# Expert rows fetched in quarters and turned by VectorE instead of TensorE

## The chip, the cores and the metric

The kernel runs on one core of a Trainium2 chip. Times are device microseconds (us) of that core from the first to the last instruction. TensorE multiplies matrices, VectorE and ScalarE work on tiles, GpSimd here issues the indirect transfers, SyncE issues the weight loads. All transfers run on the core's 16 DMA engines.

## The reference

A sequence of 256 tokens of width 1024 goes through two layers, each a mixer (mLSTM, latent attention, spatial gating) and a mixture of experts, and then through a last attention block. Only the expert stage is touched. It is, cut to what matters:

```python
h = rms_norm(x, ffn_norm)                      # (256, 1024), gain per feature
# coarse top-1 over 4 groups, then top-2 of its 8 experts: two (expert, weight) per token
def expert_block(rows, rw, e):                 # the tokens that chose expert e
    xi = h[rows]
    g = silu(xi @ w1[e]) * (xi @ w3[e])        # w1, w3: (1024, 256)
    return (g @ w2[e]) * rw[:, None]           # w2: (256, 1024), added into the token's row
x = x + sum over the 32 experts
```

Everything is float32. Each expert has 3 MB of weights, 32 experts make 100.7 MB a layer, and all of them are read.

## The kernel before, in words

The 32 experts of a layer are handled two at a time, in 16 pairs. A pair has 128 slots, 64 for each of its experts; a slot holds a token or nothing. 256 tokens choose 512 experts, so on average 32 slots of a pair are filled. A branch of its own, which runs only if an expert has more than 64 tokens, is not taken here.

**Weights.** SyncE (`load_pair`, L589) fills a ring of six slots of 2 MB. A pair takes three: the first and the second half of w1 and w3 (`UP_LO`, `UP_HI`: four transfers of 512 KB each) and w2 (`DOWN`: two of 1 MB). Even pairs use slots 2, 3, 4, odd pairs 5, 0, 1, so two pairs fit. SyncE waits, in order, until TensorE has given a slot back (`freed`), then issues. Pairs 0 and 1 are loaded during the mixer, as its slots come free; the next layer's mixer weights follow the last pair in the same queue.

**Rows.** At the start of the expert stage x is stored to HBM (`x_store`, L825 and L831). `route` (VectorE) finds for each slot its token, or 256 for none; TensorE's `by_slot` writes a table of 128 slots by 16 pairs into bank 7, and `set_rows` (L2130) makes row numbers of it, capped so that slot 0 always has a row. `fetch` (GpSimd, L839) issues for each pair one indirect transfer: partition s of `x_rows` receives the 4 KB row of slot s, and slots with no token are skipped by a bounds check. Pair 0's rows are gathered without it, by products with a one-hot matrix (L1400), and scaled by ScalarE (L1919). Two buffers of `x_rows` alternate.

**Products of a pair**, in TensorE's order (`expert_pair`, L915): 32 up products (L935) into bank 5; four turns of the next pair's rows (`gather(0)`, L875) into bank 4; the combine of the pair before for columns 0 to 511 (L886), which adds its rows into the sums by a one-hot matrix in three bfloat16 parts; two turns of the hidden rows into bank 7 (L952); the combine for columns 512 to 1023; 16 down products (L964) into banks 5 and 6; four more turns (`gather(1)`) into bank 4. Slot `UP_LO` is given back at the start of the second half of the up products, `UP_HI` at the first turn, `DOWN` at the fifth.

**The other engines in a pair.** ScalarE: SiLU (L1687), then two copies of the down banks (L1694). VectorE: the slot's one-hot row (L2018), hidden = silu times the other half (L2046), `gain_half(0)` (L2037: bank 4 times the norm weight into `xg`), the copy of the turned hidden rows (L2052), the splitting of the down rows (L2025, L2028, L2031), and between these `gain_half(1)`. Each engine takes its instructions in this order; waits are on counters (semaphores).

**Layout.** Feature d = 8 p + k lies on partition p of `xg[:, :, k, :]`, so a turn for one k reads every eighth element of the fetched rows.

Of the kernel before, what the change touches and what calls it, by code (L numbers as in the profile page):

```python
# [21 lines left out]
P = 128  # L22
# [18 lines left out]
NO_TOKEN = 256.0  # L41
FFN_AT = 11
# [5 lines left out]
          if h * M_DIM < 128 * (c + 1) and 128 * c < (h + 1) * M_DIM]  # L48
# [19 lines left out]
                ("zeros", 2 * P), ("token", NT), ("row_limit", 1), ("piece", 6)]  # L68
# [69 lines left out]
def constant_table():  # L138
# [18 lines left out]
        "row_limit": np.where(p == 0, SEQ - 1.0, NO_TOKEN),  # L157
# [42 lines left out]
def program(nc, io, out, mixer=True, second=True):  # L200
    with ExitStack() as ctx:
# [86 lines left out]
        rows_at = nxt(PAIRS).bitcast(I32)  # L288
        over_rows_at = nxt(OVER_PAIRS).bitcast(I32)
# [231 lines left out]
        LAYER_ROWS = [16 * (PAIRS // 2 - 1), 16 * (PAIRS // 2)]  # L521
# [6 lines left out]
        rows_known = sem("rows_known")  # L528
        stored = sem("stored")

        PAIR_SEMS = ("turn_done", "gathered", "xg_ready", "up_done", "silu_ready",
# [38 lines left out]
        store_row = x_store.rearrange("(t p) d -> p t d", p=P)  # L570

# [4 lines left out]
        def _(sp):  # L576
# [60 lines left out]
            for l in range(DEPTH):  # L637
# [26 lines left out]
                with sp.If(n_over > 0):  # L664
# [9 lines left out]
                    sp.wait_ge(extra_sums[l], OVER_PAIRS + 1)  # L674
# [54 lines left out]
        def _(pool):  # L729
# [26 lines left out]
            last_row = pool.to_reg(SEQ - 1)  # L756
# [6 lines left out]
            for l in range(DEPTH):  # L763
# [81 lines left out]
                for pair in range(1, PAIRS):  # L845
                    if pair >= 2:

                        pool.wait_ge(main["gathered"], 2 * (l * PAIRS + pair - 1))
                    fetch(pair, rows_at, rows_landed[pair % 2])
                pool.wait_ge(over_ready, l + 1)  # L850
                n_over = pool.value_load(overint[0:1, l, CELLS_OVER:CELLS_OVER + 1], min_val=0, max_val=2)
                with pool.If(n_over > 0):
                    pool.wait_ge(main["gathered"], 2 * (l + 1) * PAIRS)
                    pool.wait_ge(extra_slots[l], OVER_PAIRS + 1)
                    for pair in range(OVER_PAIRS):
                        if pair >= 2:
                            pool.wait_ge(extra[l]["gathered"], 2 * (pair - 1))
                        fetch(pair, over_rows_at, extra_rows[l])
                        pool.wait_ge(extra_rows[l], 16 * (pair + 1))
# [10 lines left out]
        def _(pe):  # L870
            def gather(half, buf, S, dst, release=None):

                for i in range(4):
                    k = 4 * half + i
                    ins = pe.transpose(dst[:, i * P:(i + 1) * P],  # L875
                                       x_rows[:, buf, :].rearrange("p (i k) -> p k i", k=KD)[:, k, :], ident)
                    if release is not None and i == 0:

                        ins.then_inc(release, 1)
                ins.then_inc(S["gathered"], 1)  # L880

# [18 lines left out]
            def close_banks(l):  # L900

                q = (l + 1) * PAIRS - 1
                for t in range(NT):
                    for n in range(2):
# [4 lines left out]
                        if t == 0 and n == 0:  # L909

                            ins.then_inc(freed[DOWN[1]], 1)
                        else:
                            ins.then_inc(acc_done, 2 if t == 0 else 1)

            def expert_pair(par, q, S, land, free, lands, fetched, rows, more=True, within_up=None):  # L915

                ahead = par == 0 or more

                pe.wait_ge(S["y_ready"], 2 * q + 1)
# [440 lines left out]
            for l in range(DEPTH):  # L1366
# [29 lines left out]
                pe.wait_ge(hots_ready, 2 * l + 1)  # L1396
                for half in range(2):
# [6 lines left out]
                    ins.then_inc(main["gathered"], 1)  # L1404
                    if half == 0:
                        pe.wait_ge(hots_ready, 2 * l + 2)
# [14 lines left out]
                def fetch_count(j, par):  # L1421

                    return 16 * j + (l * LAYER_ROWS[1 - par] + 16)

                for par in range(2):
                    expert_pair(par, q0 + par, main, landed, freed, land_count(0), fetch_count(0, par), rows_landed,
                                within_up=gates_by_slot if par == 0 else None)
                with pe.Fori(1, last) as j:
                    for par in range(2):
                        expert_pair(par, 2 * j + (q0 + par), main, landed, freed, land_count(j), fetch_count(j, par),  # L1430
                                    rows_landed)
                for par in range(2):
                    if par:
                        pe.wait_ge(over_ready, l + 1)
                        n_over = pe.value_load(overint[0:1, l, CELLS_OVER:CELLS_OVER + 1], min_val=0, max_val=2)
                    expert_pair(par, 2 * last + (q0 + par), main, landed, freed, land_count(last),
                                fetch_count(last, par), rows_landed, more=False)

                close_banks(l)
                with pe.If(n_over > 0):  # L1440
# [12 lines left out]
                    pe.wait_ge(extra_rows[l], 16)  # L1453
                    for half in range(2):
                        gather(half, 0, S, bank[4 + 2 * half])
# [1318 lines left out]
```

## Time and profile before

| | |
|---|---|
| median of 3 runs | 1051.01 us (1050.06 to 1054.14) |
| profiled execution, span | 1051.5 us, and nothing around it |
| expert stage of layer 1, of layer 2 | about 157.6 to 396 us, about 550 to 791 us |
| TensorE busy | 1031.5 us, 98% |
| VectorE, ScalarE, GpSimd busy | 397.2, 279.3, 97.9 us |
| HBM read | 286.99 MB |

The page of a profile gives busy times, a picture of the span in 40 slices (26.3 us each) with the bytes that were moved, the DMA queues, the chain of work that ended last, and the costliest groups of instructions by line. Tables of stretches and timelines are asked from the trace; PE is TensorE, PEld its weight loads, DVE VectorE, ACT ScalarE, POOL GpSimd, SP SyncE. A busy TensorE says only that products lay back to back, not what they waited on before that.

### The profile page before, as it was taken

What the parts mean: (1) busy time and instruction counts of PE and PEld (TensorE: products, weight loads), DVE (VectorE), ACT (ScalarE), POOL (GpSimd) and SP (SyncE); (2) the same over time, 40 slices, a digit from 0 to 9 for tenths busy, and PEclk for the clock granted to TensorE, in tenths of its full rate; (3) what the DMA queues carried; (4) which work ended last, traced back from release to release, by engine and by line L of the source; (5) the groups of instructions that cost most, each with busy time, mean ns of one, the idle gap of its engine ahead of it and who ended that gap; (6) DMA issues with size and microseconds to landing.
All of it is one profiled execution on the core that took longest, in us unless ns stands there. A gap on an engine that the chain in (4) does not pass through costs nothing.

```text
span 1051.5 us, 12900 instructions
## 1 busy us (share of the span) xinstructions
PE 1031.5 (98%) x4599; PEld 535.9 (51%) x4599; DVE 397.2 (38%) x970; ACT 279.3 (27%) x540; POOL 97.9 (9%) x144
## 2 busy tenths in 40 slices
PE   8999999999999999999999999999999999999998
PEld 4787654333333434777654333333334756855443
DVE  2362343443344441452343444344431221445221
ACT  4355331111111113354341111111112004565200
POOL 1320221000000002210220000000000200000000
PEclk9999999999999999999999999999999999999999
DMA  8646258999999997245258999999979626842000
GB/s 294 223 147 253 80 200 307 411 411 413 412 411 411 414 368 241 74 176 225 81 201 324 412 411 413 413 411 412 414 300 368 253 29 148 324 161 80 0 1 40
DMA packets 95325, 280.44 MB, mean 267 GB/s; under 512 B 15957, under 2 KB 29699, under 8 KB 86960
## 3 DMA queue, kind: packets, MB, share of 16 engines
q1 hardware_dynamic: 90208, 273.27, 68.5%
q0 software_dynamic: 5072, 6.56, 1.8%
q8 instruction: 29, 0.48, 0.2%
q14 instruction: 16, 0.13, 0.0%
HBM read 286.99 MB, written 4.72 MB: 277 GB/s over the span
## 4 chain that ended last, share of the span: by engine, by line
PE 88%; SPq 7%; DMA 2%; ACT 1%; issue 1%; DVE 1%; DVEq 0%; ACTq 0%
PE bank L935 17%; PE bank L1523 11%; PE bank L964 9%; PE bank L1051 9%; PE bank L886 6%; SPq L598 5%; PE bank L1254 5%; PE bank L1066 4%; PE bank L875 3%; PE bank L1501 3%; PE bank L1672 3%; PE bank L1541 3%; PE bank L1657 3%; DMA ring<-in_w 2%; SPq L604 1%
## 5 line engine op out<-in xcount | busy, mean ns | idle before, releaser
L935 PE MATMUL bank<-ring,arena 128*64 128x512 f32 x1024 | 228.5, 596 | 1.5 <-DMA ring<-in_w 1.5
L935 PEld LDWEIGHTS bank<-ring,arena 128*64 128x64 f32 x1024 | 71.1, 137 | 132.8 <-issue 124.1
L964 PE MATMUL bank<-ring,arena 128*64 128x512 f32 x512 | 116.9, 598 | 0.0
L1523 PE MATMUL bank<-ring,xfT 128*128 128x512 f32 x256 | 113.4, 596 | 0.0
L1051 PE MATMUL bank<-ring,xfT 128*128 128x384 f32 (+2 forms) x256 | 96.1, 526 | 2.5 <-DMA ring<-in_w_in 2.5
L886 PE MATMUL bank<-arena 128*128 128x512 bf16 x384 | 93.3, 379 | 0.0
L1694 ACT ACTIVATE arena<-bank 128x512 bf16<-128x512 f32 (+1 forms) x64 | 38.2, 597 | 190.4 <-PE bank L964 190.4
L2025 DVE TENSOR_TENSOR arena<-bank,arena 128x512 f32<-128x512 f32 x60 | 41.5, 691 | 119.4 <-ACT arena L1694 119.4
L1523 PEld LDWEIGHTS bank<-ring,xfT 128*128 128x128 f32 x256 | 47.4, 190 | 55.5 <-issue 55.0
L964 PEld LDWEIGHTS bank<-ring,arena 128*64 128x64 f32 x512 | 33.9, 136 | 68.4 <-issue 68.4
L1051 PEld LDWEIGHTS bank<-ring,xfT 128*128 128x128 f32 x256 | 47.7, 192 | 40.0 <-issue 26.6
L1687 ACT ACTIVATE arena<-bank,arena 128x256 f32<-128x256 f32 x32 | 15.2, 475 | 198.6 <-PE bank L935 198.5
L839 POOL DMA_INDIRECT arena<-x_store,arena x30 | 30.7, 1024 | 370.8 <-PE bank L875 355.3
L2046 DVE SCALAR_TENSOR_TENSOR arena<-arena,bank 128x256 f32<-128x256 f32 x32 | 15.4, 480 | 113.2 <-ACT arena L1687 113.2
L1254 PE MATMUL bank<-ring,xfT 128*128 128x512 f32 x128 | 57.4, 596 | 0.0
L875 PEld LDWEIGHTS bank<-consts,arena 128*128 128x128 f32 x240 | 31.3, 195 | 48.7 <-issue 48.7
L886 PEld LDWEIGHTS bank<-arena 128*128 128x128 bf16 x384 | 37.8, 99 | 32.5 <-issue 1.6
L1066 PE MATMUL bank<-xfT,ring 128*128 128x256 f32 x192 | 43.0, 380 | 0.0
L875 PE MATMUL bank<-consts,arena 128*128 128x128 f32 x240 | 42.7, 300 | 0.0
L2037 DVE TENSOR_TENSOR arena<-bank,row_gain 128x512 f32<-128x512 f32 x60 | 41.2, 687 | 3.5
L1066 PEld LDWEIGHTS bank<-xfT,ring 128*128 128x128 f32 x192 | 36.2, 190 | 5.3
L2031 DVE TENSOR_TENSOR arena<-arena 128x512 bf16<-128x512 f32 x60 | 38.5, 682 | 0.0
(383 smaller groups left out, 1161.6 us busy)
## 6 DMA issues: line engine op xcount, KB each, us to landing
ring<-in_w SPq DMA_DIRECT2D x256, 512.0 KB
ring<-in_w SPq DMA_DIRECT2D x64, 1024.0 KB, 12.7
ring<-in_w_in SPq DMA_DIRECT2D x14, 2048.0 KB, 19.8
ring<-in_w_in SPq DMA_DIRECT2D x8, 1536.0 KB, 13.9
ring<-in_w_out SPq DMA_DIRECT2D x6, 2048.0 KB
x_store<-x POOLq DMA_DIRECT2D x4, 512.0 KB, 6.1
ring<-in_w_up_moba SPq DMA_DIRECT2D x1, 2048.0 KB
ring<-in_w_up_sb SPq DMA_DIRECT2D x1, 2048.0 KB
```

Source lines behind the costliest of these rows:

```text
L598: sp.dma_start(up_view(s)[:, i, w].rearrange("p k f -> p (k f)"), src)\
L875: ins = pe.transpose(dst[:, i * P:(i + 1) * P], x_rows[:, buf, :].rearrange("p (i k) -> p k i", k=KD)[:, k, :], ident)
L886: ins = pe.matmul(bank[2 * t + n][:, :], onehotT[:, par, t * P:(t + 1) * P], y_parts[:, par, i, n, :], start=False, stop=False, skip_group ...
L935: ins = pe.matmul(bank[5][CELL * e:CELL * (e + 1), :], xg[:, par, 4 * h + k, at:at + CELL], view[:, e, :, k, :], start=(h == 0 and k == 0) ...
L964: ins = pe.matmul(bank[5 + n][CELL * e:CELL * (e + 1), :], turned[:, par, c, CELL * e:CELL * (e + 1)], down_view(s)[:, e, c, n * HALF:(n + ...
L1051: ins = pe.matmul(dst[:, 0:w], xfT[:, k, t * P:(t + 1) * P], unit_view(u, w)[:, k, :], start=(k == 0), stop=(k == KD - 1))
L1066: ins = pe.matmul(dst[:, at:at + SEQ], unit_view(u, M_WIDTH)[:, k, c * P:(c + 1) * P], xfT[:, k, :], start=(k == 0), stop=(k == KD - 1))
L1254: ins = pe.matmul(bank[plan[name][0]][:, :], xfT[:, k, t * P:(t + 1) * P], unit_view(n, HALF)[:, k, :], start=(first and k == ks[0]), stop ...
L1523: ins = pe.matmul(dst[:, :], xfT[:, k, t * P:(t + 1) * P], w[:, k, :], start=(k == 0), stop=(k == KD - 1))
L2025: dve.tensor_tensor(y_rest[:, n, :], bank[5 + n][:, :], y_parts[:, par, 0, n, :], ALU.subtract)\
L2031: dve.tensor_tensor(y_parts[:, par, 2, n, :], y_rest[:, n, :], y_parts[:, par, 1, n, :], ALU.subtract).then_inc(S["low_ready"], 1)
L2037: dve.tensor_tensor(xg[:, par, 4 * half:4 * half + 4, :], src[:, :].rearrange("p (k s) -> p k s", k=4), row_gain_in[:, 4 * half:4 * half + ...
```

## The change

Each row of x in HBM is read as four quarters of 1 KB. For a pair, four indirect transfers g = 0..3 are issued; transfer g brings to partition 32 q + i quarter q of the row of slot 32 g + i. One VectorE instruction that transposes in blocks of 32x32 then puts all 128x1024 values where TensorE's eight turns and VectorE's two multiplications put them, without the norm weight; ScalarE multiplies it on, in place, in eight instructions. Bank 4 is free of turns, so the down products go to banks 4 and 6. The row numbers now differ per partition and quarter: VectorE spreads the table by slot group (`group_rows`), TensorE multiplies it with a one-hot of the lane (`spread_rows`), and VectorE adds the quarter (`set_rows`).

```diff
@@ gpsimd, fetch
-                    pool.indirect_dma_start(x_rows[:, pair % 2, :], None, x_store,
-                                            bass.IndirectOffsetOnAxis(at[:, pair:pair + 1], 0),
-                                            bounds_check=last_row, oob_is_err=False).then_inc(land, 16)
+                    for g in range(P // SLOTS):
+                        n = g * (at.shape[-1] // QUARTERS) + pair
+                        w = D // QUARTERS
+                        pool.indirect_dma_start(x_rows[:, pair % 2, g * w:(g + 1) * w], None, store_quarter,
+                                                bass.IndirectOffsetOnAxis(at[:, n:n + 1], 0),
+                                                bounds_check=last_quarter, oob_is_err=False).then_inc(land, 16)
...
-                        pool.wait_ge(main["gathered"], 2 * (l * PAIRS + pair - 1))
+                    elif pair > 2:
+                        pool.wait_ge(main["rows_turned"], l * (PAIRS - 1) + pair - 2)
@@ tensor, expert_pair
-                pe.wait_ge(S["y_ready"], 2 * q + 1)
...
-                if ahead:
-
-                    pe.wait_ge(rows[1 - par], fetched)
-                    gather(0, 1 - par, S, bank[4], free[UP_HI[par]])
 
                 pe.wait_ge(S["low_ready"], 2 * q + 1)
-                combine(1 - par, 0, None if ahead else free[UP_HI[par]])
+                combine(1 - par, 0, free[UP_HI[par]])
...
-                            ins = pe.matmul(bank[5 + n][CELL * e:CELL * (e + 1), :],
+                            ins = pe.matmul(bank[DOWN_BANKS[n]][CELL * e:CELL * (e + 1), :],
...
-                if ahead:
-                    pe.wait_ge(S["xg_ready"], 2 * q + 3)
-                    gather(1, 1 - par, S, bank[4], free[s])
+
+            def spread_rows(dst, n, signal):
+
+                pe.matmul(dst[:, 0:P // SLOTS * n], slot_lane.rearrange("p q i -> p (q i)"), token_rows[:, :, 0:n], start=True, stop=True)\
+                  .then_inc(signal, 1)
@@ tensor, behind the gather of pair 0
+                pe.wait_ge(hots_ready, 3 * l + 3)
+                spread_rows(bank[7][:, 2 * P:], PAIRS, tables_made)
@@ scalar
+            def gain_rows_turned(par, q, S, turns):
+
+                act.wait_ge(S["rows_turned"], turns)
+                for half in range(2):
+                    for i in range(4):
+                        k = 4 * half + i
+                        ins = act.activation(xg[:, par, k, :], xg[:, par, k, :], ACT.Copy, scale=row_gain_in[:, k:k + 1])
+                    ins.then_inc(S["xg_ready"], 1)
...
                 act.activation(silu[:, par, :], bank[5][:, 0:DE], ACT.Silu, scale=tables[:, par, 2, 0:1])\
                    .then_inc(S["silu_ready"], 1)
+                if not last:
+                    gain_rows_turned(1 - par, q + 1, S, turns)
...
+                    if n == 1:
+                        act.nop().then_inc(free[DOWN[par]], 1)
@@ vector, expert_pair
-                gain_half(1, q + 1, S, bank[4], 1 - par)
...
+            def turn_fetched(par, S, land, count):
+
+                dve.wait_ge(land, count)
+                dve.transpose(xg[:, par, :, :].rearrange("p k (g i) -> p g k i", i=SLOTS),
+                              x_rows[:, par, :].rearrange("p (g r k) -> p g k r", g=P // SLOTS, k=KD))\
+                   .then_inc(S["rows_turned"], 1)
...
-                    gain_half(0, q + 1, S, bank[4], 1 - par)
+                    turn_fetched(1 - par, S, land, count)
@@ vector, route
-                set_rows(rows_at, bank[7][:, P:P + PAIRS])
...
+                group_rows(bank[7][:, P:P + PAIRS]).then_inc(hots_ready, 1)
...
+                dve.wait_ge(tables_made, 3 * l + 2)
+                set_rows(rows_at, bank[7][:, 2 * P:2 * P + QUARTERS * PAIRS]).then_inc(rows_known, 1)
...
+            def group_rows(src):
+
+                groups, n = P // SLOTS, src.shape[-1]
+                return dve.scalar_tensor_tensor(token_rows[:, :, 0:n], src.unsqueeze(1).broadcast_to([P, groups, n]),
+                                                float(QUARTERS), const["slot_group"].unsqueeze(2)
+                                                .broadcast_to([P, groups, n]), ALU.mult, ALU.mult)
...
-                dve.tensor_scalar(at, src, NO_TOKEN, const["row_limit"], ALU.add, ALU.min).then_inc(rows_known, 1)
+                return dve.tensor_scalar(at, src, const["row_base"], const["row_limit"], ALU.add, ALU.min)
```

Not shown: the counters' new numbers, the same edits in the branch that is not taken, the constants, and `slot_lane`, one 128x128 comparison of VectorE in the mixer.

## Rows read from the trace of the kernel before

**Rows 1.** The page: TensorE's busy time, and GB/s in 40 slices of the span

```profile
PE 1031.5 (98%) x4599; PEld 535.9 (51%) x4599; DVE 397.2 (38%) x970; ACT 279.3 (27%) x540; POOL 97.9 (9%) x144
...
GB/s 294 223 147 253 80 200 307 411 411 413 412 411 411 414 368 241 74 176 225 81 201 324 412 411 413 413 411 412 414 300 368 253 29 148 324 161 80 0 1 40
```

**Rows 2.** The page: the chain that ended last, by line

```profile
PE bank L935 17%; PE bank L1523 11%; PE bank L964 9%; PE bank L1051 9%; PE bank L886 6%; SPq L598 5%; PE bank L1254 5%; PE bank L1066 4%; PE bank L875 3%; PE bank L1501 3%; PE bank L1672 3%; PE bank L1541 3%; PE bank L1657 3%; DMA ring<-in_w 2%; SPq L604 1%
```

**Rows 3.** Stretches: start:end, length, busy per engine, PEclk, DMA share, GB/s

```profile
172.00:352.00 180.00, 180.00 (x860) 70.10 (x858) 76.11 (x150) 28.32 (x43) 13.18 (x13) 1.00 1.02 411
352.00:379.00 27.00, 27.00 (x130) 10.45 (x126) 13.71 (x41) 3.21 (x6) 0.00 (x0) 1.00 1.03 413
565.00:745.00 180.00, 180.00 (x860) 70.08 (x860) 76.13 (x150) 28.27 (x43) 13.19 (x13) 1.00 1.02 411
745.00:762.00 17.00, 15.67 (x76) 5.84 (x74) 7.36 (x20) 1.67 (x3) 0.00 (x0) 1.00 1.03 413
```

**Rows 4.** TensorE's timeline late in layer 1: start, duration, line, operation

```profile
349.47 7.09 PE L935 MATMUL bank<-ring,arena 128*64 128x512 f32 x32
356.49 0.72 PE L875 MATMUL bank<-consts,arena 128*128 128x128 f32 x4
357.05 1.46 PE L886 MATMUL bank<-arena 128*128 128x512 bf16 x6
...
363.54 0.71 PE L875 MATMUL bank<-consts,arena 128*128 128x128 f32 x4
364.18 7.09 PE L935 MATMUL bank<-ring,arena 128*64 128x512 f32 x32
...
379.05 7.26 PE L935 MATMUL bank<-ring,arena 128*64 128x512 f32 x32
```

**Rows 5.** The same at the end of layer 2: idle time before, and its releaser

```profile
746.02 3.65 PE L935 MATMUL bank<-ring,arena 128*64 128x512 f32 x16 [0.44 <-DMA ring<-in_w]
...
761.83 3.65 PE L935 MATMUL bank<-ring,arena 128*64 128x512 f32 x16 [0.89 <-DMA ring<-in_w]
...
776.93 3.65 PE L935 MATMUL bank<-ring,arena 128*64 128x512 f32 x16 [0.19 <-DMA ring<-in_w]
```

**Rows 6.** Stretches: the DMA's drain behind layer 2's experts

```profile
775.00:780.00 5.00, 4.81 (x26) 1.35 (x21) 1.71 (x5) 0.00 (x0) 0.00 (x0) 1.00 0.41 165
```

**Rows 7.** GpSimd's DMA queue, 172 to 352 us, then 565 to 745: packets, MB, share

```profile
q0 software_dynamic: 1728, 1.19, 2.1%
...
q0 software_dynamic: 1728, 1.75, 2.8%
```

**Rows 8.** Timeline of all engines as layer 1's experts begin, 155 to 173 us

```profile
155.56 1.14 ACT L1919 ACTIVATE arena<-bank,row_gain 128x128 f32<-128x128 f32 x4 [3.15 <-PE bank L1400]
155.83 0.23 DVE L2130 TENSOR_SCALAR arena<-bank,consts 128x16 int32<-128x16 f32 x1 [0.34 <-PE bank L1388]
...
157.88 1.17 POOL L839 DMA_INDIRECT arena<-x_store,arena  x1 [7.78 <-DMA x_store<-x]
...
162.32 5.61 SPq L598 DMA_DIRECT2D ring<-in_w  x8
...
165.35 0.72 PE L875 MATMUL bank<-consts,arena 128*128 128x128 f32 x4
...
166.36 0.68 DVE L2037 TENSOR_TENSOR arena<-bank,row_gain 128x512 f32<-128x512 f32 x1
...
167.62 0.42 DVE L2052 COPY arena<-bank 128x256 f32<-128x256 f32 x1 [0.58 <-PE bank L952]
168.81 3.65 PE L964 MATMUL bank<-ring,arena 128*64 128x512 f32 x16
...
172.81 0.81 SPq L604 DMA_DIRECT2D ring<-in_w  x2
```

**Rows 9.** The instructions of L839, the indirect fetches

```profile
DMA to landing us min/median/max: 3.2/7.0/8.4
```

**Rows 10.** ScalarE's groups by shape: a walk over x, eight floats apart

```profile
L1892 ACT ACTIVATE arena<-x 128x1024 f32<-128x1024 f32 x2 | 4.1, 2040 | 0.0
```

More of the change, by code:

```diff
@@ L41 @@
 NO_TOKEN = 256.0
+QUARTERS, SLOTS = 4, 32
+DOWN_BANKS = (4, 6)
 FFN_AT = 11
@@ L870, in _ @@
         def _(pe):
[L871 to L880, printed above, removed]
             def combine(par, n, release=None):
@@ L908, in close_banks, with expert_pair @@
                                         start=False, stop=True, skip_group_check=True)
-                        if t == 0 and n == 0:
-                            ins.then_inc(freed[DOWN[1]], 1)
-                        else:
+                        if (t, n) != (0, 0):
                             ins.then_inc(acc_done, 2 if t == 0 else 1)
-            def expert_pair(par, q, S, land, free, lands, fetched, rows, more=True, within_up=None):
-                ahead = par == 0 or more
-                pe.wait_ge(S["y_ready"], 2 * q + 1)
+            def expert_pair(par, q, S, land, free, lands, within_up=None):
                 for h, s in ((0, UP_LO[par]), (1, UP_HI[par])):
@@ L1429, in _ @@
                     for par in range(2):
-                        expert_pair(par, 2 * j + (q0 + par), main, landed, freed, land_count(j), fetch_count(j, par),
-                                    rows_landed)
+                        expert_pair(par, 2 * j + (q0 + par), main, landed, freed, land_count(j))
                 for par in range(2):
@@ L1435, in _ @@
                         n_over = pe.value_load(overint[0:1, l, CELLS_OVER:CELLS_OVER + 1], min_val=0, max_val=2)
-                    expert_pair(par, 2 * last + (q0 + par), main, landed, freed, land_count(last),
-                                fetch_count(last, par), rows_landed, more=False)
+                    expert_pair(par, 2 * last + (q0 + par), main, landed, freed, land_count(last))
                 close_banks(l)
@@ L1452, in _ @@
                         ins.then_inc(extra_sums[l], 1)
-                    pe.wait_ge(extra_rows[l], 16)
-                    for half in range(2):
-                        gather(half, 0, S, bank[4 + 2 * half])
+                    pe.wait_ge(extra_slots[l], OVER_PAIRS + 1)
+                    spread_rows(bank[6][:, P:], OVER_PAIRS, extra_sums[l])
                     with pe.Fori(0, n_over) as j:
@@ L1683, in _, with expert_pair @@
             step = Chain(act, act_step)
-            def expert_pair(par, q, S, last=False):
+            def gain_rows_turned(par, q, S, turns):
[5 more added lines that the diff above has]
+                    ins.then_inc(S["xg_ready"], 1)
+            def expert_pair(par, q, S, turns, free, last=False):
                 act.wait_ge(S["up_done"], q + 1)
@@ L1693, in expert_pair @@
                     act.wait_ge(S["down_done"], 2 * q + (n + 1))
-                    act.activation(y_rest[:, n, :] if last else y_parts[:, par, 0, n, :], bank[5 + n][:, :], ACT.Copy)\
+                    if n == 1:
+                        act.nop().then_inc(free[DOWN[par]], 1)
+                    act.activation(y_rest[:, n, :] if last else y_parts[:, par, 0, n, :], bank[DOWN_BANKS[n]][:, :],
+                                   ACT.Copy)\
                        .then_inc(S["high_ready"], 1)
@@ L1928, in _ @@
                     for par in range(2):
-                        expert_pair(par, 2 * j + (q0 + par), main)
+                        expert_pair(par, 2 * j + (q0 + par), main, 2 * j + (q0 + par + 1 - l), freed)
                 for par in range(2):
-                    expert_pair(par, 2 * last + (q0 + par), main, last=(par == 1))
+                    expert_pair(par, 2 * last + (q0 + par), main, 2 * last + (q0 + par + 1 - l), freed, last=(par == 1))
                 act.wait_ge(over_ready, l + 1)
@@ L2534, in _ @@
                     expert_pair(par, 2 * last + (q0 + par), main,
-                                2 * PAIR_LINKS * last + (l * LAYER_LINKS + par * PAIR_LINKS), more=False)
+                                2 * PAIR_LINKS * last + (l * LAYER_LINKS + par * PAIR_LINKS),
+                                rows_landed[1 - par], fetch_count(last, par), more=False)
                 n_over = dve.value_load(overint[0:1, l, CELLS_OVER:CELLS_OVER + 1], min_val=0, max_val=2)
@@ L2559, in _ @@
                     link(dve.tensor_copy(tables[:, 0, 1:3, 0:OVER_PAIRS], made[:, 1:3, :]))
-                    dve.tensor_scalar(over_rows_at, made[:, 0, :], NO_TOKEN, const["row_limit"], ALU.add, ALU.min)\
-                       .then_inc(extra_slots[l], 1)
-                    for half in range(2):
-                        gain_half(half, 0, S, bank[4 + 2 * half], 0)
+                    group_rows(made[:, 0, :]).then_inc(extra_slots[l], 1)
+                    dve.wait_ge(extra_sums[l], OVER_PAIRS + 1)
+                    set_rows(over_rows_at, bank[6][:, P:P + QUARTERS * OVER_PAIRS]).then_inc(extra_slots[l], 1)
+                    turn_fetched(0, S, extra_rows[l], ROWS_LAND)
                     with dve.Fori(0, n_over) as j:
                         for par in range(2):
-                            expert_pair(par, 2 * j + par, S, 2 * PAIR_LINKS * j + (OVER_LINKS + par * PAIR_LINKS))
-                    dve.wait_ge(extra_sums[l], OVER_PAIRS + 1)
+                            expert_pair(par, 2 * j + par, S, 2 * PAIR_LINKS * j + (OVER_LINKS + par * PAIR_LINKS),
+                                        extra_rows[l], 2 * ROWS_LAND * j + ROWS_LAND * (par + 2))
+                    dve.wait_ge(extra_sums[l], OVER_PAIRS + 2)
                 with dve.Else():
```

75 lines of the change are left out of this document (41 added, 34 removed).

## The prediction

> **What bounds the kernel now.** The page says TensorE: 98% busy [rows 1], and nearly all lines that the chain of waits names are TensorE products, the expert stages' first (up products L935, down products L964, combines L886) [rows 2]. A reader who stops there prices the change by the products that it takes off TensorE. The same page's GB/s line stands at 411 to 414 through both expert stages [rows 1], so the second view is the table of stretches: from 172 to 352 us and from 565 to 745 us the 16 DMA engines are busy for a share of 1.02 and move 411 GB/s [rows 3]. Both are full there. Which ends last is read in TensorE's timeline. In the middle of a layer one pair of experts takes 364.18 - 349.47 = 14.71 us with no gap [rows 4]. At the end of the second layer the second half of the up products waits for weights, 0.44, 0.89 and 0.19 us in pairs 13, 14 and 15 [rows 5], 1.5 us in all. From the first of these to the last, two pairs later, is 776.93 - 746.02 = 30.91 us, or 15.45 us a pair: that is the pace at which weights land. So the weights come 15.45 - 14.71 = 0.74 us a pair too slowly, and TensorE lives on the two pairs that were loaded ahead until that lead is used up in the last pairs. In the first layer it is used up just in the last pair, whose 32 up products take 7.26 us where those of the pairs before take 7.09 [rows 4], 0.17 us of waiting. The DMA then drains at once: a share of 0.41 from 775 to 780 us [rows 6]. Each expert stage therefore ends when its weights have landed, plus a fixed tail of products that the change leaves alone.
>
> **What is removed.** Eight TensorE turns a pair. In the pair of [rows 4] the first four take 357.05 - 356.49 = 0.56 us of TensorE's time, the second four 364.18 - 363.54 = 0.64; 1.20 us a pair, so TensorE's own period goes to about 13.5 us, and 30 pairs lose 36 us of work. By the paragraph above it shortens nothing but the waits: TensorE is early by 1.2 us more in each pair, uses up its lead in the first third of the layer, and from there waits some 2 us a pair for weights. Ring slots come free earlier, but the DMA has no idle time to start them in. The gain that can be seen is the first pairs' (below).
>
> **What is added to the DMA.** One fetch of a pair's rows is 128 descriptors of 4 KB and 16 semaphore writes; most slots hold no token and are skipped, but the trace counts a small packet for each. Two stretches of 180 us, one in each layer, hold 1728 software packets each (12 fetches of 144) with different bytes: 1.19 MB at a share of 2.1%, 1.75 MB at 2.8% [rows 7]. As engine time that is 0.021 x 180 x 16 = 60.5 us and 80.6 us; as rows of 4 KB, 291 and 427, with 1437 and 1301 small packets. Two equations give 158 ns for a 4 KB row and 10 ns for a small packet. So the 114 small packets of a fetch of 30 rows cost 1.1 us of engine time, 0.07 us of 16 engines. A second view agrees: with fetches 411 GB/s, behind the last fetch (352 to 379 us) and nearly without (745 to 762 us) 413 [rows 3], 0.5% of 14.7 us, again 0.07 us. The change makes four fetches of it: 576 packets a pair, 120 of 1 KB and 456 small. 342 more small ones are 3.4 us of engine time. The 1 KB pieces carry the same bytes; each costs a quarter of a row (40 ns) if nothing comes on top, 10 ns more if each also pays a small packet's time, so 0 to 1.2 us more. Together 3.4 to 4.6 us over 16 engines, 0.21 to 0.29 us a pair; I take 0.25. It falls on 14 pairs of each layer (the fetch for pair 1 lies before the DMA is full): 3.5 us a layer, 7.0 us in all. Bounds: 0, if small packets fit beside the weights' own; about double, 14 us, if the four fetches of a pair bunch on some engines, since the slowest one lands last.
>
> The Trainium skill's page "DMA: Bandwidth & Descriptors", section "Why small descriptors are slow (HBM only)", speaks against the change too: about 3 cycles on top of each packet's 32-byte beats. At the 850 MHz that the page gives the fabric, 9 more beats a row and 4 for a small packet make an estimate of (30 x 9 + 342 x 4) / 0.85 = 1.9 us of engine time, 0.12 us a pair, 3.4 us in all, and by it the predicted time would be 1055.4 us. No row here shows a beat; the measured 10 ns decides.
>
> **What moves at the start of a layer.** The row numbers are ready at 156.06 us now (155.83 plus 0.23), and the fetch for pair 1 starts at 157.88, held by the store of x [rows 8]. With the change the numbers first go through another product on TensorE, which stands in its queue behind the second half of pair 0's gather, just ahead of the up products, and a vector step behind it that must not be done before. Its result is there some 0.4 us after that gather, an estimate (two steps like the 0.23 us of L2130): the fetch starts about 158.3 us, and the up products, and with them the first freed slot (weights issued at 162.32 [rows 8]), come 0.2 to 0.3 us later. Four fetches then hold GpSimd up to 1.17 us each [rows 8], some 1.2 us from start to start, so the last starts at 162 and lands 3.2 to 7.0 us later [rows 9]: 165 to 169 us, I take 167. VectorE, which needs it from 166.4 on (where L2037 stands now [rows 8]), then turns 128x1024 in one instruction. The trace has no such turn. Below, it costs two of the 0.68 us instructions of 512 columns that it replaces [rows 8], 1.4 us; above, the 2.04 us in which ScalarE walks 128x1024 of x with the same stride of eight floats [rows 10]. Its input walk is that one, so I take 2.0. Behind it in VectorE's queue is the copy of the turned hidden rows (L2052, 167.62 now), behind that the down products (168.81 now) [rows 8]: 167 + 2.0 + 0.5, and a handover, makes 169.8, one us late. With no turns after the down products, pair 1 starts about 0.4 us late. Slot 4's weights, issued at 172.81 [rows 8], go out about 1 us later while the queue is nearly empty; slot 5's some 0.4 later. I charge 0.5 us a layer, 1.0 in all (bounds: -0.3, since a landing at 165 leaves nothing late, and 2.5 a layer).
>
> **What is hidden.** Later, the turn's 2.0 us delay TensorE's own chain: from the end of the up products, 1.0 to 1.1 us until hidden is written (165.35 to 166.36 and a little more), 2.0 turn, 0.5 copy, 0.1 handover, 3.65 down [rows 8], then 7.09 up [rows 4]: 14.4 us, under the weights' 15.45 + 0.25. Its cover is 1.3 us; a turn over 3.3 us would end it. Eight ScalarE scalings of 128x128 (four of them take 1.14 us now [rows 8]) are 2.3 us between SiLU and the copies of the down products; they end about 5.5 us after the up products, when the first down bank is just done. GpSimd's 4 to 5 us a pair lie in a period of 15, and rows fetched have nearly two periods to land in. The fourth fetch of the late pairs meets full DMA queues, which these 30 us cover. Bank changes, the dropped wait on bank 5 and the 32-wide table built in the mixer, under a wait, cost nothing.
>
> **Sum.** 1051.5 (the span profiled) + 7.0 + 1.0 = 1059.5. The median of the runs shown is 0.5 us under that span, so 1059.0 us.
>
> **Rivals.** (a) TensorE's gain is real, because the weights could land faster than 15.45 us a pair once slots come free sooner. For it: the chain's shares [rows 2]. Against it: a DMA share of 1.02 for 180 us on end [rows 3]. Price: 1.2 x 30 = 36 us, 1015 us; half of it 1033. (b) Not slower: the small packets run in the shadow of the weights' packets, and the first fetch lands by 165 us. Then 0 to 2 us are left, and the 1.7 us of waits at the layers' ends stay: 1051 to 1053. The two GB/s readings differ by only 2, the rounding of each being 0.5. It decides below about 0.15 us a pair. (c) The added packets cost double, on the engine that lands last: 14 + 2, 1067 us. For it: the drain of [rows 6], where 0.41 means that some engines had run out while others still brought weights. (d) The turn takes over 3.3 us, and VectorE's chain takes the DMA's place: at 4.1 us (twice 2.0), 16.5 us a pair against 15.45, about 28 us, 1080. Nothing in the trace speaks for it. The granted clock stayed 1.00 in the stretch with the waits of 0.44 and 0.89 us [rows 3]; a fall in longer waits would first eat TensorE's spare 1.3 us.
>
> **Chances.** The forecast (1055 to 1063) 0.50, (a) 0.08, (b) 0.25, (c) 0.12, (d) 0.05. About 0.5% (5.3 us) is what a measurement of this kernel can tell from no change. Faster: (a), 0.08. Same: (b) and the lower edge of the forecast, 0.29. Slower: the rest, 0.63. The range goes from 1050.5, with (b), to 1069, with (c); outside lie (a), (d) and a little of (c).
>
> **What would show it.** Right: L875 gone from the expert stages; waits for weights at the second half of the up products in two thirds of the pairs, 1 to 2 us each, in place of three; up products 15.6 to 15.8 us apart; still 410 GB/s; 576 software packets a pair at about 4% of the engines. Wrong: pairs under 15 us apart at the same bytes (rival a), or TensorE waiting for VectorE's copy L2052 beyond the first pair (rival d). The start is wrong if pair 0's down products come over 2 us or not at all late.

## The result: 1073.06 us, 2.1% slower

The changed kernel takes 1073.06 us (median of three runs, 1072.46 to 1073.42) against 1051.01: a ratio of 1.021, 95% interval 1.0183 to 1.0238. The forecast was 1059.0 with a range up to 1069. The direction was right and the size was not: 22 us came where 8 were expected. The profiled execution spans 1070.9 us, 19.4 more than before. That is less than the 22.05 us between the medians, because the execution of the kernel before that was profiled is a long one: it spans 1051.5 us, and in a later series this kernel spans 1048.5 us at its median time of 1050.83. In both kernels 2.2 to 2.3 us of a time lie outside the span.

### The profile after

Stretches of the changed kernel (columns as in [rows 3]):

```profile
172.00:352.00 180.00, 163.03 (x719) 62.25 (x730) 77.49 (x131) 56.01 (x137) 47.97 (x48) 0.97 1.01 396
352.00:379.00 27.00, 24.22 (x114) 9.22 (x116) 15.06 (x33) 8.12 (x22) 4.00 (x4) 1.00 1.02 410
565.00:745.00 180.00, 161.04 (x722) 63.37 (x734) 79.61 (x132) 56.73 (x139) 51.25 (x52) 0.98 1.01 394
```

TensorE is busy for 17 to 19 us less in each 180 us, and yet the kernel is slower: it is no longer TensorE that is full. The DMA moves 396 and 394 GB/s where it moved 411 [rows 3]. These two figures mix two things, because the changed kernel reaches its full stream later. From 203 us on, over the same 164 us, only the stream itself is left. The changed kernel:

```profile
203.00:367.00 164.00, 148.34 (x662) 56.23 (x669) 70.54 (x119) 50.06 (x123) 43.20 (x44) 0.98 1.03 405
```

and the kernel before, in the same stretch:

```profile
203.00:367.00 164.00, 164.00 (x784) 63.73 (x782) 69.12 (x137) 24.78 (x38) 10.94 (x11) 1.00 1.02 412
```

405 GB/s against 412, for one part of the loss. The other is seen in the timeline of the changed kernel's engines as layer 1's experts begin, the counterpart of [rows 8]:

```profile
158.47 0.34 DVE L2136 TENSOR_SCALAR arena<-bank,consts 128x64 int32<-128x64 f32 x1 [0.66 <-PE bank L959]
...
159.70 1.18 POOL L852 DMA_INDIRECT arena<-x_store,arena  x1 [9.98 <-DVE arena L2136]
161.18 1.03 POOL L852 DMA_INDIRECT arena<-x_store,arena  x1 [0.30 <-issue]
162.51 1.00 POOL L852 DMA_INDIRECT arena<-x_store,arena  x1 [0.30 <-issue]
163.82 1.00 POOL L852 DMA_INDIRECT arena<-x_store,arena  x1 [0.30 <-issue]
...
163.00 5.68 SPq L608 DMA_DIRECT2D ring<-in_w  x8
...
170.35 2.01 DVE L2034 STREAM_TRANSPOSE arena<-arena 128x1024 f32<-128x1024 f32 x1 [3.22 <-DMA arena<-x_store,arena]
172.28 0.38 DVE L2049 COPY arena<-bank 128x256 f32<-128x256 f32 x1
...
172.81 5.35 PE L951 MATMUL bank<-ring,arena 128*64 128x512 f32 x16 [3.78 <-DVE arena L2049]
177.96 4.49 PE L926 MATMUL bank<-ring,arena 128*64 128x512 f32 x20
...
178.23 0.81 SPq L614 DMA_DIRECT2D ring<-in_w  x2
```

Read it downwards. The four gathers for pair 1 are issued 1.3 us apart, the last at 163.82. From 163.00 SP sends out eight loads of weights, and the last gather lands behind them, at 170.3. By the trace's times from issue to landing, the first two gathers, issued ahead of the weights, take 2.9 and 2.2 us, the third and the fourth 5.3 and 6.5; in layer 2 it is 2.7, 2.1, 5.1 and 6.5. VectorE stands 3.22 us before its turn, the copy of the hidden rows (L2049) stands behind the turn, and pair 0's down products stand 3.78 us for the copy. They start at 172.81 instead of 168.81 [rows 8]; their granted clock is 0.51 from 172.80 to 176.00, the lower of TensorE's two levels, and they take 5.35 us instead of 3.65. The slot that they release is filled from 178.23 instead of 172.81 [rows 8], and between 178 and 180 us the DMA moves 81 GB/s where it moved 410. In the 45 us from the first up product the DMA moves 304 GB/s, before 350: 2.07 MB less, 5 us of a full stream.

Where the 19.4 us lie, from TensorE's timelines (us):

| | before | after | difference |
|---|---|---|---|
| first up product of layer 1 | 157.61 | 158.29 | +0.7 |
| first up product to first closing product, layer 1 | 235.19 | 245.09 | +9.9 |
| from there to layer 2's first up product | 157.25 | 154.04 | -3.2 |
| the same stage of layer 2 | 237.02 | 244.87 | +7.9 |
| layer 2's closing products' start to the next block's first long product | 6.76 | 9.82 | +3.1 |
| its first 64 products | 27.70 | 28.86 | +1.2 |

### The profile page after: what moved, and what is told of

Read it like the earlier page. It is cut to its first block, busy times and chain, and to the rows that moved or that the text cites. A ratio compares the mean times of both kernels' runs of the same rounds, so it can differ in the third digit from the quotient of the medians.

```text
span 1070.9 us, 12650 instructions
## 1 busy us (share of the span) xinstructions
PE 1001.9 (94%) x4329; PEld 523.2 (49%) x4363; DVE 414.1 (39%) x944; ACT 351.3 (33%) x780; POOL 187.6 (18%) x234
## 4 chain that ended last, share of the span: by engine, by line
PE 62%; SPq 24%; DMA 5%; issue 5%; ACT 2%; DVE 2%; POOL 1%; another core or an unknown queue 0%; DVEq 0%; POOLq 0%; ACTq 0%
SPq L608 19%; PE bank L1506 11%; PE bank L1040 9%; PE bank L926 7%; PE bank L1243 5%; SPq L614 5%; PE bank L951 4%; PE bank L1055 4%; DMA ring<-in_w 3%; PE bank L1484 3%; PE bank L1655 3%; PE bank L1524 3%; PE bank L1640 3%; DMA arena<-x_store,arena 1%; PE bank L1389 1%
## 5 line engine op out<-in xcount | busy, mean ns | idle before, releaser
L926 PE MATMUL bank<-ring,arena 128*64 128x512 f32 x1024 | 235.3, 605 | 24.4 <-DMA ring<-in_w 24.4
L852 POOL DMA_INDIRECT arena<-x_store,arena x120 | 120.4, 1004 | 296.5 <-DVE arena L2034 249.4
L926 PEld LDWEIGHTS bank<-ring,arena 128*64 128x64 f32 x1024 | 83.0, 139 | 167.4 <-issue 156.5
L951 PE MATMUL bank<-ring,arena 128*64 128x512 f32 x512 | 120.3, 611 | 21.5 <-DVE arena L2049 21.5
L1674 ACT ACTIVATE arena<-arena,row_gain 128x128 f32<-128x128 f32 x240 | 73.6, 389 | 81.5 <-DVE arena L2034 81.5
L889 PE MATMUL bank<-arena 128*128 128x512 bf16 x352 | 86.6, 379 | 5.1 <-issue 5.1
L951 PEld LDWEIGHTS bank<-ring,arena 128*64 128x64 f32 x512 | 41.1, 139 | 88.3 <-issue 88.3
L1506 PEld LDWEIGHTS bank<-ring,xfT 128*128 128x128 f32 x256 | 48.0, 192 | 56.1 <-issue 55.5
L1040 PEld LDWEIGHTS bank<-ring,xfT 128*128 128x128 f32 x256 | 47.1, 190 | 38.6 <-issue 23.0
L2034 DVE STREAM_TRANSPOSE arena<-arena 128x1024 f32<-128x1024 f32 x30 | 60.8, 2028 | 6.3 <-DMA arena<-x_store,arena 6.3
L889 PEld LDWEIGHTS bank<-arena 128*128 128x128 bf16 x384 | 34.9, 98 | 56.9 <-issue 26.0
L1243 PEld LDWEIGHTS bank<-ring,xfT 128*128 128x128 f32 x128 | 23.4, 190 | 25.3 <-issue 24.9
## 6 DMA issues: line engine op xcount, KB each, us to landing
ring<-in_w SPq DMA_DIRECT2D x256, 512.0 KB, 13.5
ring<-in_w_in SPq DMA_DIRECT2D x14, 2048.0 KB, 15.9
```

Source lines behind the costliest of these rows:

```text
L852: pool.indirect_dma_start(x_rows[:, pair % 2, g * w:(g + 1) * w], None, store_quarter, bass.IndirectOffsetOnAxis(at[:, n:n + 1], 0), bound ...
L889: ins = pe.matmul(bank[2 * t + n][:, :], onehotT[:, par, t * P:(t + 1) * P], y_parts[:, par, i, n, :], start=False, stop=False, skip_group ...
L926: ins = pe.matmul(bank[5][CELL * e:CELL * (e + 1), :], xg[:, par, 4 * h + k, at:at + CELL], view[:, e, :, k, :], start=(h == 0 and k == 0) ...
L951: ins = pe.matmul(bank[DOWN_BANKS[n]][CELL * e:CELL * (e + 1), :], turned[:, par, c, CELL * e:CELL * (e + 1)], down_view(s)[:, e, c, n * H ...
L1040: ins = pe.matmul(dst[:, 0:w], xfT[:, k, t * P:(t + 1) * P], unit_view(u, w)[:, k, :], start=(k == 0), stop=(k == KD - 1))
L1243: ins = pe.matmul(bank[plan[name][0]][:, :], xfT[:, k, t * P:(t + 1) * P], unit_view(n, HALF)[:, k, :], start=(first and k == ks[0]), stop ...
```

## Experiments

Four theories were put against each other (a closing product adds the last pair's rows to the sums at the end of a layer; the next block is the mixer or the last attention block): the start of a layer (the wait above), the stream (the gathers themselves take DMA time from the weights), the clock (what its fall behind a wait adds), and, for the part behind the second expert stage, the code fetch.

### The start alone: pair 1's rows from fixed rows

```
+ for g in range(4):
+     pool.dma_start(x_rows[0:SLOTS, 1, g * w:(g + 1) * w], x_store[0:SLOTS, g * w:(g + 1) * w]).then_inc(rows_landed[1], 16)
  pool.wait_ge(rows_known, l + 1)
- for pair in range(1, PAIRS):
+ for pair in range(2, PAIRS):
```

> The changed kernel, but pair 1's rows are taken from fixed rows (four plain transfers of the same 128 KB, issued before the row numbers are known), so the rows of pair 1 are the wrong ones; all later pairs as in the changed kernel. Theory of the start: VectorE's turn no longer waits 3.2 us, the down products of pair 0 start near 169.8, pair 1's up products near 173.5; 4 to 5 us a layer come back, 1063 to 1065 us. Theory of the stream: 1072 to 1073, and 405 GB/s in both.

Measured: 1062.02 us, 11.0 less than the changed kernel (ratio to the kernel before in the same series 1.0105, 95% interval 1.0088 to 1.0122; such a ratio can differ a little from the quotient of two medians). TensorE's timeline:

```profile
168.50 3.65 PE L955 MATMUL bank<-ring,arena 128*64 128x512 f32 x16 [0.49 <-DVE arena L2053]
171.96 7.07 PE L930 MATMUL bank<-ring,arena 128*64 128x512 f32 x32
```

The down products start at 168.50 at full clock. The two stages take 239.7 and 239.9 us, 5.4 and 5.0 less. The stream theory by itself, 1072 to 1073, is out; but the stream stayed at 406 GB/s, so both costs stand side by side.

### The same place in another way: VectorE's copy ahead of its turn

```
- if ahead:
-     turn_fetched(1 - par, S, land, count)
  dve.wait_ge(S["turn_done"], q + 1)
  dve.tensor_copy(turned[:, par, :, :], ...).then_inc(S["turned_ready"], 1)
+ if ahead:
+     turn_fetched(1 - par, S, land, count)
```

> In the changed kernel VectorE copies hidden's turn before it turns the fetched rows of the next pair; nothing else differs. Theory of the start (the wait for pair 1's fourth fetch holds the copy, and with it pair 0's down products, by 3 to 4 us): the down products of pair 0 start near 169 instead of 172.81, their clock does not fall (3.65 us instead of 5.35), pair 1's up products start near 173.7 instead of 178; 3.5 to 4.5 us a layer come back, 1064 to 1066 us in all, and the stream stays at 405 GB/s. Theory of the stream (all of the loss is the lower rate of the weights' transfers): the start is filled up again from the ring of slots, and the time stays at 1072 to 1073.

Measured: 1065.93 us (1.0138, 1.0121 to 1.0155), 7.1 less.

```profile
168.67 3.65 PE L951 MATMUL bank<-ring,arena 128*64 128x512 f32 x16
173.62 7.09 PE L926 MATMUL bank<-ring,arena 128*64 128x512 f32 x32 [1.30 <-ACT arena L1674]
187.05 7.04 PE L926 MATMUL bank<-ring,arena 128*64 128x512 f32 x32
200.43 7.04 PE L926 MATMUL bank<-ring,arena 128*64 128x512 f32 x32
```

The gathers land as late as ever, but now only pair 1's own products wait for them, 1.30 us. The order of two instructions on one engine was worth two thirds of the start's loss. The last two rows show something else: pairs that wait for nothing are 200.43 - 187.05 = 13.38 us apart, where the changed kernel has 13.95: there TensorE waits about 0.5 us in every pair for the copy behind the turn.

### What the clock adds

Sixteen products of zeros on TensorE in pair 0, ahead of the wait:

```
  pe.wait_ge(land[s], lands(s))
+ if within_up is not None:
+     add_zeros(16)
  pe.wait_ge(S["turned_ready"], q + 1)
```

> The changed kernel with 16 products of zeros on TensorE in pair 0 of each layer, just before it waits for the turned hidden rows, so that it does not stand idle there; the wait itself stays. If the fall of the granted clock behind that wait matters (5.35 us instead of 3.65 for pair 0's down products): 1.5 to 1.7 us a layer, 1069.5 to 1070.5 us. If pair 1's rows, not the clock, set when its up products start: 1072 to 1073.

Measured: 1066.98 us (1.0151, 1.0134 to 1.0168), 6.1 less and twice what the clock theory gave.

```profile
167.65 3.61 PE L974 MATMUL bank<-consts 128*128 128x512 bf16 x16
172.01 3.65 PE L953 MATMUL bank<-ring,arena 128*64 128x512 f32 x16 [0.74 <-DVE arena L2051]
175.49 7.04 PE L926 MATMUL bank<-ring,arena 128*64 128x512 f32 x32
```

In layer 1 the wait is still there, filled with work of no use; the down products keep 3.65 us. From the first up product to pair 1's first it is 18.41 us here and 19.67 in the changed kernel, 1.3 less; in layer 2 it is 17.60 and 19.56, 2.0 less. So the clock is a real part of the start's cost, and 3.2 us of the two layers are traced to it, as forecast. The stages are 3.4 and 1.7 us shorter; what else made the 6.1 us stays open.

### The stream: empty gathers in the kernel before

```
  fetch(pair, rows_at, rows_landed[pair % 2])
+ if pair >= 2:
+     for g in range(3):
+         pool.indirect_dma_start(none_rows[:, g, :], None, x_quarter,
+             bass.IndirectOffsetOnAxis(none_at[:, 0:1], 0), bounds_check=last_quarter, oob_is_err=False)
...
```

> The kernel before, with three more gathers a pair from pair 2 on in which every row number is out of range, so that they move no row and leave only what a gather itself costs in the queues (POOL issues them right behind the real one; pair 1 has none, and the start of a layer is as before). Theory of the stream: 411 GB/s fall to about 405 in the expert stretches, 0.2 to 0.3 us a pair, 1057 to 1059 us. Theory that the start alone costs: 1051 to 1052. If the small gathers cost more than the rows' quarters did (480 skipped rows a pair against 384): up to 1062.

Measured: 1057.68 us against 1050.83 (1.006, 1.0043 to 1.0077): +6.9. Gathers that move nothing cost as much as the change's stream was forecast to cost, and they lower the stream to where the change has it, 406 GB/s. The second kernel differs in one number, `none_rows[0:32, ...]` and `none_at[0:32, ...]`:

> The kernel before with three empty gathers a pair as in the earlier run, but each over 32 partitions instead of 128: 96 skipped rows a pair instead of 384. If a skipped row costs DMA time: a quarter of the 6.9 us is left, 1052 to 1054 us, 409 to 410 GB/s. If a gather costs what it costs whatever its rows (its 16 closing packets): 1057 to 1058 us and 405 to 406 GB/s.

Measured: 1052.39 us against 1051.58 (0.9999, 0.999 to 1.0009). The stretch from 203 us with 128 rows to an empty gather:

```profile
203.00:367.00 164.00, 161.09 (x761) 62.48 (x769) 66.75 (x132) 24.79 (x38) 47.34 (x44) 1.00 1.03 406
```

and with 32:

```profile
203.00:367.00 164.00, 163.71 (x780) 63.67 (x782) 68.51 (x135) 25.34 (x39) 42.97 (x44) 1.00 1.03 410
```

The software queue from 203 to 352 us (packets, MB, share of the engines), with 128 rows:

```profile
q0 software_dynamic: 2880, 1.04, 2.8%
```

and with 32:

```profile
q0 software_dynamic: 2400, 1.03, 2.6%
```

The same calls, the same 16 closing increments, a quarter of the rows: nearly the whole cost is gone. What costs is the skipped row. 6.85 us x 16 engines / (28 pairs x 384 rows) is 10.2 ns of one DMA engine for a row that moves nothing. (At that price 96 rows would cost 1.7 us. The interval of the run with 96 ends at +0.9 us, and the stream is 2 GB/s lower, so the price is not shown to hold for a few rows.) It doesn't go by packets: 30 empty gathers add 1440 to the 1440 of the kernel before, 48 each, and those of 32 rows 960, 32 each, two thirds, at hardly any cost.

### Is TensorE's saving real?

In both kernels, layer 2 loads only 64 of 1024 columns of w3's second half:

```
+ if l == 1 and h == 1 and w == 1:
+     dst, src = dst[:, 0:64], src[:, 0:64]
```

> The changed kernel, but in the second layer only 64 of the 1024 columns of w3's second half are loaded (in each of 16 pairs 0.98 of 6.3 MB are left out; the slots keep older weights there). The first layer is the control. If TensorE's 0.76 us a pair (14.71 against 13.95) are really saved and only hidden by the weights: the second layer is TensorE's, 14 us a pair behind a late start, about 229 to 231 us from the first up product to the first closing product instead of 244.9; the kernel takes 1057 to 1060 us, and its second layer is some 5 us shorter than that of the kernel before with the same cut. If VectorE's chain is the next bound instead (the copy behind the turn): 14.5 us a pair or more, 237 us or more.

> The kernel before with the same cut of the second layer's weights. TensorE's 14.71 us a pair set the pace, so the second layer takes 235 to 236 us instead of 237.0 and the kernel 1049 to 1050 us. If the weights had been its bound by much (15.45 us a pair, as the prediction reckoned from the last waits), the second layer would lose 5 us or more.

Measured: 1057.49 us with the change (1.0055, 1.0035 to 1.0075), 1049.88 without (0.9981, 0.9971 to 0.9991). The second expert stage takes 230.78 us with the change (244.87 with all weights) and 235.02 without (237.02). In the kernel with the change, two pairs of this layer:

```profile
641.37 3.65 PE L953 MATMUL bank<-ring,arena 128*64 128x512 f32 x16 [0.49 <-DVE arena L2051]
...
655.31 3.65 PE L953 MATMUL bank<-ring,arena 128*64 128x512 f32 x16 [0.49 <-DVE arena L2051]
```

13.94 us a pair against 14.7, and no wait for weights. The saving on TensorE is real, it beats the kernel before by 4.2 us in this layer in spite of the late start, and with all weights to be loaded none of it is seen. The second run says how thin the margin was: with a sixth fewer weights the kernel before gains only 2.0 us in this layer. There TensorE's pace and the weights were nearly level, and the weights came last by the waits of the last pairs alone.

### Behind the second expert stage: who releases a slot

The change also moved the release of each layer's last down slot from the first closing product (TensorE) to ScalarE, ahead of its copy. Put back:

```
- if n == 1:
+ if n == 1 and not last:
      act.nop().then_inc(free[DOWN[par]], 1)
...
- if (t, n) != (0, 0):
+ if (t, n) == (0, 0):
+     ins.then_inc(freed[DOWN[1]], 1)
+ else:
...
```

> The changed kernel, but the last pair's down slot is released again by the first closing product, as in the kernel before, and not by ScalarE ahead of its copy. Theory of the code fetch (behind the last expert stage TensorE stands idle 3.8 us instead of 1.1, because the next block's weights go out 1 us earlier relative to the closing products, and the packet of TensorE's own code queues behind them): the idle time goes to 1 to 2 us and the first products of the next block run at the full clock, 3 to 4 us in all, 1069 to 1070 us. If the idle time is from something else (the place of the code): 1073.

Measured: 1067.98 us (1.0142, 1.0125 to 1.0159), 5.1 less. The timeline at the end of layer 2 in the changed kernel:

```profile
802.29 3.76 PE L910 MATMUL bank<-arena 128*128 128x512 f32 x8
802.45 11.04 SPq L693 DMA_DIRECT2D ring<-in_w_in  x4
...
809.85 2.47 PE L997 MATMUL bank<-consts,x 128*128 128x128 f32 x16 [3.80 <-issue]
812.11 28.86 PE L1506 MATMUL bank<-ring,xfT 128*128 128x512 f32 x64
```

TensorE's with the release put back:

```profile
802.52 3.71 PE L910 MATMUL bank<-arena 128*128 128x512 f32 x8
807.12 1.97 PE L999 MATMUL bank<-consts,x 128*128 128x128 f32 x16 [0.90 <-issue]
809.10 27.70 PE L1508 MATMUL bank<-ring,xfT 128*128 128x512 f32 x64
```

And the DMA queues (packets, MB, share) around the idle time, in the changed kernel from 806 to 809 us:

```profile
q1 hardware_dynamic: 578, 1.18, 102.4%
q8 instruction: 1, 0.02, 2.2%
```

with the release put back, from 803.5 to 805 us:

```profile
q1 hardware_dynamic: 30, 0.05, 30.8%
q8 instruction: 1, 0.02, 5.2%
```

One packet of code (the queue named instruction) moves in either window; TensorE's first product follows it by 2.4 to 3.1 us in these two kernels and in the kernel before. With the release put back it moves between 804.0 and 804.5, 1.5 to 2.0 us behind the start of the closing products, while the queues are nearly empty. In the changed kernel the next block's weights (2 MB each) are sent 0.16 us behind that start, in the kernel before 1.16, the queues are full again from 804.5, and the packet moves between 807.0 and 807.5, among 578 others of that window. Then the granted clock is 0.50 from 812 to 814 us and 0.79 over the 8 us from 809.85. That the release makes the wait is shown by the run. That TensorE waits for this packet is read from its place alone, as the trace names no releaser here. The Trainium skill's page "Runtime: NRT & Kernel Launch", section "Instruction fetch mechanics", says that code comes in blocks of 16 KB by DMA and that a taken branch out of the loaded blocks stalls until its block is there; the packet's 0.02 MB and its place behind the branch around the overflow experts agree.

### Both repairs, and fewer skipped rows

> The changed kernel with both repairs: VectorE copies the turned hidden rows ahead of its turn of the fetched rows, and the last pair's down slot is released by the first closing product. If the two costs are separate (the start of a layer; the entry of the next block), their gains add: 1073 - 7.1 - 5.1 = 1061 us. If both act through the same slack: 1064 to 1066. What then stands above the kernel before (10 us) should be the skipped rows of the gathers, 7 us, and up to 2 us at the starts.

Measured: 1059.75 us (1.0082, 1.0066 to 1.0099), 13.3 less than the changed kernel; the single gains add to 12.2. They are separate costs, and 8.5 us are left above the kernel before (1051.26 in this series). Then, on top, `for g in (0, 2)` in the fetch and `ROWS_LAND = 16 * 2`:

> The same, with two gathers a pair instead of four: the slots 32 to 63 of each expert are not fetched (their rows are left out; most experts have fewer than 32 tokens). The skipped rows go from 480 to about 224 a pair, against 96 in the kernel before. By 10 ns a skipped row: one third of the 7 us is left, 408 to 409 GB/s. The last gather for pair 1 is issued 2.6 us earlier, so its turn no longer waits and pair 1's up products start near 172. Together 1054 to 1056 us. If a gather's bytes and calls mattered and not its skipped rows, the time would be 1057 to 1059.

Measured: 1052.09 us (1.001, 1.000 to 1.002), level with the kernel before.

```profile
203.00:367.00 164.00, 150.23 (x667) 51.13 (x672) 73.10 (x118) 49.19 (x126) 19.93 (x20) 0.98 1.02 410
...
167.88 3.65 PE L953 MATMUL bank<-ring,arena 128*64 128x512 f32 x16
171.37 7.04 PE L928 MATMUL bank<-ring,arena 128*64 128x512 f32 x32
```

410 GB/s, and pair 1 follows pair 0 with no wait. The expectation counts its rows wrongly: a pair of the changed kernel has 512 row numbers of which some 128 carry a quarter, so 384 are skipped (480 is the count of the run with empty gathers), and with 256 numbers some 130 are skipped. It is not a version to use, since it leaves rows out. It shows that even with most of its costs taken away the change comes out level here, not ahead: what it saves is not on the path.

## Where the prediction was right and where it failed

- **The bound: right, by a thin margin.** The weights' DMA sets the stages, and 1.2 us a pair off TensorE shortens nothing (rival a is out by the result and by the two kernels with fewer weights). TensorE's lead lasted for half of the layer, to 282 us, and not for a third.
- **TensorE's own period, 13.5 us: short by 0.45.** It is 13.95, because of the copy behind the turn, a wait that the prediction reckoned under "hidden" and found covered, as it is. Without that order it is 13.38.
- **The turn, 2.0 us: right**, 2.01 to 2.03. Rival (d) is out, though the sign that was named for it, TensorE waiting for VectorE's copy beyond the first pair, is there at about 0.5 us a pair: the sign was too wide, since the weights cover that wait.
- **The stream, 0.25 us a pair, 7.0 in all: right in size**, between the two ends, and against rival (b) at 0 and (c) at 14. Three empty gathers a pair cost 6.9, and with both repairs 8.5 us are left, of which the late starts of pair 1 (0.4 and 1.05 us, from first up product to first up product) are a part. Its unit was named wrongly: 10 ns were put on a small packet and 576 packets were forecast for a pair; the trace has 192 (four of 48), at 2.6% of the engines and not 4%. The 10 ns are those of a skipped row. The change skips 384 a pair where the kernel before skips some 96, 288 more and 5.1 us at 10.2 ns. That the 96 further pieces that carry bytes cost as much again each, 1.7 us, is an estimate from the same price; no run separates it. There was luck in the 10 ns too: the two shares that it was solved from are rounded to a tenth of a per cent, which leaves 6 to 15 ns. Sized from the Trainium skill's page "DMA: Bandwidth & Descriptors", section "Why small descriptors are slow (HBM only)", it was an estimate of 3.4 us, half of what the empty gathers cost.
- **The start of a layer, 0.5 us charged: the step that failed.** It cost 5.0 to 5.4 in each by the traces, 11.0 in all by the run that takes it away. Three terms of it were too small. The row numbers came at 158.81, so that the first gather started at 159.70 (158.3 forecast) and the last at 163.82 (162 forecast). The landing was taken as 5 us from issue, between the least and the median of [rows 9], whose median of 7.0 was nearer: it took 6.5, behind the weights issued at 163.00, which the forecast itself had within 0.6 us of the last gather. Together pair 0's down products came 3.0 us later than reckoned. And a wait of 3.8 us was not worked through: the clock falls behind it, pair 1 starts 4.9 us late and not 0.4, and the slots that it releases late are those for which the DMA stands ready with nothing else to move (81 GB/s). By its own measure (0.5 us charged for a pair 1 that is 0.4 late) the price was right and the lateness wrong. The ends of -0.3 and 2.5 us did not hold it either.
- **The moved release: left out, the second step that failed.** It stands in no term of the sum, and no work covered it: 5.1 us by the runs, 3.1 + 1.2 of them seen behind layer 2.
- **What would show it.** Waits for weights came in the later pairs, at up to 2.40 us rather than 1 to 2 (2.40 at 282.12, 0.92 at 393.25), with seven pairs between these two in 15.9 us each (15.6 to 15.8 forecast). "Wrong if pair 0's down products come over 2 us late" was the sign that fired, at 4.0.

Start 11.0, stream 6.9 and release 5.1 make 23.0, one more than the 22.05 us measured; each is a difference of runs that scatter by 1 to 2 us. Between the layers the profiled execution of the changed kernel is 3.2 us shorter, 1.9 of it in the idle time ahead of layer 2's mixer, 0.68 us instead of 2.60, also put down to nothing that the profile shows. As the profiled execution of the kernel before is some 3 us longer than its median, this gain may not be in the medians at all; no run tells.

## What to carry to other kernels

Where a transfer is split in four, price its last part and what stands in the consumer's queue behind the wait for it: in a strictly ordered engine queue, put what is ready ahead of what waits for a DMA. An engine may be 98% busy and still have nothing to give, if a full DMA stream ends last. And price every signal that a diff moves: a buffer given back 1 us sooner cost 4 to 5 us, it seems by letting weights pass ahead of one packet of code.

## What was not expected of the hardware

- A row skipped by its number being out of range costs 10.2 ns of a DMA engine, without a packet of its own (48 packets for 128 such rows, 32 for 32); 384 a pair took 412 GB/s down to 406.
- In layer 1 the gathers issued 3.3 and 1.8 us ahead of eight 512 KB loads of weights land 2.9 and 2.2 us after issue, those issued 0.5 us ahead of the loads and 0.8 us behind them take 5.3 and 6.5.
- What looks like TensorE's code for the next block queues with the data: 3.80 us idle with the weights ahead of it, 0.90 without, and 1.2 us more in the next 64 products by the clock.
- The length of a wait does not decide by itself whether the clock falls. In the changed kernel it fell behind waits of 3.78, 2.40, 2.00 and 1.97 us (16 products in 5.3 us at 282.12, 346.74 and 728.64), and stayed at 1.00 behind others of 2.35, 2.33 and 1.98 (3.65 us at 314.40, 760.83 and 792.15).
